# Another order for the first tiles of a fused decoder layer, and for its pooling

## What was changed

x of half 0 is loaded ahead of all weight tiles but the first, and x of half 1 is asked for when the fifth tile is in. Tile v0 alone is multiplied raw on half 0, from a buffer of its own that ScalarE fills, and g0, z0, z1, gb1 and gb2 follow on normed half 0; half 1 then goes raw through v0, g0 and z0. Tiles 4 and 5 load into slots of their own. The sigmoid of g0 on half 1 stands ahead of the evictions of z1, gb1 and gb2 on half 1. Pooling of chunks 4 to 7 stands ahead of the gating (`glu`) of chunks 4 and 5 in both passes, and the sums for the layer norm stand two groups earlier in pass 0 and one in pass 1, with 12 half taps ahead of the statistics in both passes (4 and 14 before).

```diff
+    raw = sb(A0, [128, 16, 512], BF16, "raw")
-    SUMS_AT = {0: (16, 0), 1: (15, 3)}
-    SQUARES_AT = {0: {(3, 3): (0, 1), (8, 3): (2, 3), (13, 0): (4, 5), (15, 3): (6, 7)},
-                  1: {(3, 3): (0, 1), (8, 3): (2, 3), (12, 3): (4, 5), (15, 1): (6, 7)}}
-    ROOT_AT = {0: (16, 1), 1: (16, 0)}
+    SUMS_AT, ROOT_AT = (15, 2), (15, 3)
+    SQUARES_AT = {(3, 3): (0, 1), (8, 3): (2, 3), (12, 0): (4, 5), (15, 0): (6, 7)}
...
+        ring = itertools.cycle(range(4))
         for i, (name, src) in enumerate(ahead):
-            add_tile(name, src, i % 4)
+            add_tile(name, src, i + 2 if s == 0 and i in (4, 5) else next(ring))
...
 # TensorE, pass 0
-                    for kind, t in RAW:
-                        w = arrive((kind, 0, t))
-                        held.append(w)
-                        raw_tile(kind, 0, w)
...
+                    e.wait_ge(dve_done, T.at("dve", "a0", 0, 15))
+                    ones_sum(("N1", 0, 0), accY, "act")
+                    for kind, t in RAW + NEXT:
+                        early[kind, t] = arrive((kind, 0, t))
+                        if kind == "v":
+                            raw_tile(kind, 0, early[kind, t])
+                        else:
+                            in_tile(kind, 0, t, early[kind, t], (0,))
                     for kind, t in RAW:
+                        raw_tile(kind, 1, early[kind, t])
                         if kind == "v":
+                            e.wait_ge(dve_done, T.at("dve", "a0", 1, 15))
+                            ones_sum(("N1", 0, 1), accH, "act")
...
 # ScalarE, pass 0
+            for k in range(4):
+                raw_u(k)
+            root(("N1", 0, 0), i_r[0])
+            for k in range(4, 16):
+                raw_u(k)
...
+                    raw_copy("g", sgst)
+                    for j in range(2):
+                        e.wait_ge(dve_done, T.at("dve", "g", 0, j, 1))
+                        e.activation(out=sgst[:, j, 512:1024], in_=sgst[:, j, 512:1024], func=AF.Sigmoid).then_inc(
+                            act_done, T.up("act", "gs", 0, j))
...
+                    for kind, t in NEXT:
+                        for oc in range(2):
+                            in_evict(kind, 0, 2 * t + oc, 1)
...
 # VectorE, both passes
                 taps((0, 1), 16, KCONV)
+                for j in range(4, 8):
+                    pool(j)
                 glu(4)
                 glu(5)
-                for j in range(4, 8):
-                    pool(j)
...
-                ahead = 4 if s == 0 else 14
+                ahead = 12
...
 # GpSimd and SyncE, which issue the loads
-                if i == 1:
-                    e.wait_ge(x0_in[2], 16)
-                if i == 2:
-                    e.wait_ge(x0_in[7], 16)
-                if i == 3:
-                    e.wait_ge(x1_in[1], 16)
+                if i == 0:
+                    e.wait_ge(x0_in[4], 16)
...
-            e.wait_ge(tile_in[1], 16)
+            e.wait_ge(tile_in[6], 16)
             for g in range(4):
                 e.dma_start(out=F[:, 1, 4 * g:4 * g + 4, :],
```

More of the change, by code:

```diff
@@ L1 @@
 import contextlib
+import itertools
 import numpy as np
@@ L292, in raw_tile @@
                 for k in range(16):
-                    if kind == "v" and (h == 0 or k < 8):
+                    if kind == "v" and h == 1:
                         e.wait_ge(dve_done, T.at("dve", "ux", h, k))
@@ L297, in raw_tile @@
                     for oc in range(2):
-                        inst = e.matmul(bks[oc], lhsT=w[:, k * 256 + oc * 128:k * 256 + oc * 128 + 128], rhs=U[:, h, k, :],
+                        inst = e.matmul(bks[oc], lhsT=w[:, k * 256 + oc * 128:k * 256 + oc * 128 + 128], rhs=raw[:, k, :],
                                         start=(k == 0), stop=(k == 15))
@@ L332, in in_tile_pairs @@
                         group((kind, s, 2 * t + oc, h), "act", w, 256, oc * 128, 16, lambda k: U[:, h, k, :], u_pace(s, h))
-                        if (n_gate, 2 * oc + h) == SUMS_AT[s]:
+                        if (n_gate, 2 * oc + h) == SUMS_AT:
                             ln_sums(s, 0)
@@ L342, in tensor @@
                 if s == 0:
-                    held = []
+                    early = {}
+                    e.wait_ge(dve_done, T.at("dve", "a0", 0, 15))
[6 more added lines that the diff above has]
+                            in_tile(kind, 0, t, early[kind, t], (0,))
@@ L344, in tensor @@
                     for kind, t in RAW:
-                        w = arrive((kind, 0, t))
-                        held.append(w)
-                        raw_tile(kind, 0, w)
+                        raw_tile(kind, 1, early[kind, t])
                         if kind == "v":
-                            e.wait_ge(dve_done, T.at("dve", "a0", 0, 15))
-                            ones_sum(("N1", 0, 0), accY, "act")
+                            e.wait_ge(dve_done, T.at("dve", "a0", 1, 15))
+                            ones_sum(("N1", 0, 1), accH, "act")
@@ L351, in tensor @@
                             e.wait_ge(dve_done, T.at("dve", "mss"))
                             ones_sum(("NM",), mss, "act", 7, 16)
-                    for (kind, t), w in zip(RAW, held):
-                        raw_tile(kind, 1, w)
                     e.wait_ge(dve_done, T.at("dve", "uTm"))
-                    for (kind, t), w in zip(RAW, held):
+                    for kind, t in RAW:
                         for oc in range(2):
-                            meta_group(kind, oc, w, oc * 128, oc)
+                            meta_group(kind, oc, early[kind, t], oc * 128, oc)
@@ L359, in tensor @@
                         leave((kind, 0, t))
-                    three = []
                     for kind, t in NEXT:
[L362 to L369, removed]
+                        in_tile(kind, 0, t, early[kind, t], (1,))
@@ L370, in tensor @@
                         if kind == "z":
                             for oc in range(2):
-                                meta_group("z", 2 + oc, w, oc * 128, oc)
+                                meta_group("z", 2 + oc, early[kind, t], oc * 128, oc)
                         leave((kind, 0, t))
@@ L531, in scalar, with raw_u @@
             e.wait_ge(cst_in, 16)
+            def raw_u(k):
+                e.activation(out=raw[:, k, :], in_=F[:, 0, k, :], func=AF.Copy, scale=gpm[:, k:k + 1]).then_inc(
+                    act_done, T.up("act", "ux", 0, k))
             for k in range(16):
@@ L641, in group_evict, with raw_copy, x_squares @@
                                     act_done, T.up("act", "grp", s, j, h))
-                if s == 0:
+                def raw_copy(kind, held):
+                    for j in range(2):
+                        e.wait_ge(mm_done, T.at("mm", kind, 0, j, 1))
+                        e.activation(out=held[:, j, 512:1024], in_=bank_of(kind, 0, j, 1), func=AF.Copy).then_inc(
+                            act_done, T.up("act", kind, 0, j, 1))
+                def x_squares(g):
+                    e.wait_ge(x1_in[g], 16)
+                    for k in range(4 * g, 4 * g + 4):
+                        x_square(1, k)
+                if s == 0:
+                    for kind, t in RAW[1:] + NEXT:
+                        if (kind, t) == NEXT[1]:
+                            x_squares(0)
+                        if (kind, t) == NEXT[2]:
+                            x_squares(1)
+                            x_squares(2)
+                        for oc in range(2):
+                            in_evict(kind, 0, 2 * t + oc, 0)
+                    x_squares(3)
+                    raw_copy("v", vst)
+                    root(("N1", 0, 1), i_r[1])
+                    root(("NM",), mrt, 16)
+                    raw_copy("g", sgst)
+                    for j in range(2):
+                        e.wait_ge(dve_done, T.at("dve", "g", 0, j, 1))
+                        e.activation(out=sgst[:, j, 512:1024], in_=sgst[:, j, 512:1024], func=AF.Sigmoid).then_inc(
+                            act_done, T.up("act", "gs", 0, j))
                     for kind, t in RAW:
@@ L646, in scalar @@
                             meta_evict(kind, j)
-                    for h in range(2):
-                        for kind, t in NEXT:
+                    for kind, t in NEXT:
+                        for oc in range(2):
+                            in_evict(kind, 0, 2 * t + oc, 1)
+                        if kind == "z":
                             for oc in range(2):
[L650 to L661, removed]
+                                meta_evict("z", 2 + oc)
+                            first_tap(0)
+                            first_tap(1)
                 n_gate = 2 if s == 0 else 0
@@ L671, in scalar @@
                                 at = (n_gate, 2 * oc + h)
-                                for j in SQUARES_AT[s].get(at, ()):
+                                for j in SQUARES_AT.get(at, ()):
                                     conv_square(s, 0, j)
```

(34 more changed lines are left out.)

## What the kernel has to compute

```python
u = rms_norm(h, g_pre_mix)                 # h: 16 meta tokens, then 2048 tokens of x; D = 2048
z, v, g, ga, gb = split(u @ w_in)          # widths 1024, 1024, 1024, 2048, 2048
y_a = causal_multiscale_pool(z) @ w_pool_out          # windows 2, 4, 8, 16, then a map per group
c = causal_depthwise_conv(v * sigmoid(g), w_dw)       # 31 taps over 1024 channels
y_b = silu(layer_norm(c)) @ w_conv_out
h = h + rms_norm((sigmoid(ga) * y_a + sigmoid(gb) * y_b) @ w_o)
h = h + rms_norm(relu(rms_norm(h) @ w_up) ** 2 @ w_down)
```

## The kernel as it stood

| | |
|---|---|
| time, median of 3 runs | 3136.71 us (3133.79 to 3739.32) |
| the profiled execution, its own time | 3136.07 us |
| its span, slowest core (all cores) | 3134.5 us (3127.3 to 3134.5) |
| TensorE busy, mean granted clock | 3054.4 us (97%), 0.990 |
| VectorE busy | 1626.9 us (52%) |
| ScalarE busy | 688.5 us (22%) |
| 16 DMA engines, moved in all | 372.47 MB, mean 119 GB/s |

### Profiler output for the unedited kernel

The page is one execution under the profiler, slowest core; times in us unless marked ns, Lnnn a source line. Parts: engine busy times, 40 slices in busy tenths (PEclk is TensorE's granted clock), DMA queues, the critical chain, the costliest instruction groups (busy, mean ns, idle before and its releaser), DMA issues.

```text
span 3134.5 us, 39198 instructions; the slowest of 8 cores (3127.3 to 3134.5 us)
## 1 busy us (share of the span) xinstructions
PE 3054.4 (97%) x14580; PEld 1405.4 (45%) x14580; DVE 1626.9 (52%) x2132; ACT 688.5 (22%) x1178; POOL 140.2 (4%) x269
## 2 busy tenths in 40 slices
PE   6999989999999999999999999999999999999996
PEld 2444434444444444444444444444444444444445
DVE  6599999755101332212769799977530122112238
ACT  3222221234211111001121222231431100100132
POOL 0000000010000000000000000001000000000000
PEclk9999999999999999999999999999999999999998
DMA  7799934498544654444784443256964444443434
GB/s 165 114 131 135 136 83 167 153 211 218 109 81 73 139 111 72 80 78 95 168 220 85 81 76 73 95 183 202 247 121 71 78 80 71 79 80 70 80 81 162
DMA packets 87465, 372.47 MB, mean 119 GB/s; under 512 B 7536, under 2 KB 11888, under 8 KB 55024
## 3 DMA queue, kind: packets, MB, share of 16 engines
q0 software_dynamic: 36624, 277.37, 45.8%
q1 hardware_dynamic: 50656, 92.60, 9.6%
HBM read 546.62 MB, written 50.33 MB: 190 GB/s over the span
## 4 chain that ended last, share of the span: by engine, by line
PE 81%; issue 11%; DVE 6%; DMA 2%; ACT 1%; DVEq 0%; SPq 0%; ACTq 0%; POOLq 0%
PE pb L284 79%; DVE cc L968 2%; DMA f<-x 1%; PE pb L313 1%; DVE pt L814 1%; PE pb L298 1%; DVE f L923 0%; DMA slot<-w_in 0%; PE pb L307 0%; DVE acq L814 0%; DVE acs L814 0%; DVE acq L818 0%; DVE f L814 0%; DVE cc L1030 0%; DVE e L818 0%
## 5 line engine op out<-in xcount | busy, mean ns | idle before, releaser
L284 PE MATMUL pb<-u,slot 128*128 128x512 bf16 x8512 | 1848.6, 380 | 5.5 <-DVE u L814 3.3
L284 PEld LDWEIGHTS pb<-u,slot 128*128 128x128 bf16 x8512 | 833.2, 98 | 1017.9 <-issue 23.0
L284 PE MATMUL pb<-hid,slot 128*128 128x512 bf16 (+1 forms) x4352 | 889.1, 367 | 1.8 <-DVE accH L814 1.8
L284 PEld LDWEIGHTS pb<-hid,slot 128*128 128x128 bf16 x4352 | 426.9, 98 | 463.6 <-issue 3.7
L1091 DVE TENSOR_TENSOR hid<-rs 128x512 bf16<-128x512 f32 x256 | 176.7, 691 | 822.4 <-ACT rs L725 822.2
L968 DVE SCALAR_TENSOR_TENSOR cc<-aa,cst,cc 128x1024 f32<-128x1024 bf16 (+1 forms) x600 | 593.2, 1063 | 0.2 <-ACT cc L629 0.2
L725 ACT ACTIVATE rs<-pb 128x512 f32<-128x512 f32 x256 | 152.6, 597 | 994.0 <-PE pb L284 974.2
L814 DVE TENSOR_TENSOR f<-pb,f 128x512 f32<-128x512 f32 (+1 forms) x208 | 134.8, 649 | 400.7 <-PE pb L284 400.1
L814 DVE TENSOR_TENSOR accY<-pb,accY 128x512 f32<-128x512 f32 x105 | 71.9, 685 | 87.2 <-ACT pb L703 86.6
L284 PE MATMUL pb<-pA,slot 128*128 128x512 bf16 x512 | 114.7, 379 | 0.0
L284 PE MATMUL pb<-pB,slot 128*128 128x512 bf16 x512 | 114.4, 379 | 0.0
(11 more groups left out here) (128 smaller groups left out, 1224.1 us busy)
## 6 DMA issues: line engine op xcount, KB each, us to landing
slot<-w_half POOLq DMA_DIRECT2D x64, 1024.0 KB, 6.2
slot<-w_up POOLq DMA_DIRECT2D x64, 1024.0 KB, 8.3
slot<-w_dn POOLq DMA_DIRECT2D x64, 1024.0 KB, 8.3
slot<-w_in POOLq DMA_DIRECT2D x56, 1024.0 KB, 11.7
h_keep<-f SPq DMA_DIRECT2D x4, 4096.0 KB, 16.0
out<-f SPq DMA_DIRECT2D x12, 1024.0 KB, 5.9
w_half<-w_o POOLq DMA_DIRECT2D x8, 1024.0 KB, 42.2
cc<-x SPq DMA_DIRECT2D x32, 256.0 KB, 9.2
```

Of the source, the lines that this page charges most:

```text
L284: inst = e.matmul(bk[:, 0:cols_n], lhsT=w[:, k * n + c0:k * n + c0 + 128], rhs=rhs(k), start=(k == 0), stop=(k == nk - 1))
```

## Forecast, written ahead of the run

TensorE was taken as the bound, busy 3054 of 3134 us, so only some 80 us idle could be won. Gains of 11 + 11.2 + 7.4, about 29 us, kept as 26, gave 3111 us, range 3099 to 3124.

## On the chip

Run time went down by 0.82%.

| | before | after |
|---|---|---|
| lowest of the runs | 3133.79 us | 3108.36 us |
| the profiled execution, its own time | 3136.07 us | 3111.79 us |
| its spans over the cores | 3127.3 to 3134.5 us | 3098.9 to 3110.3 us |
| TensorE's mean granted clock, core by core | 0.990 to 0.991 | 0.994 to 0.997 |

The ratio of the times is 0.9918, 95% interval [0.9898, 0.9937]: 0.8% faster, 26 us, inside 2%. In some executions the cores of one die ran at a lower clock and took longer; the ratio leaves these out, the median of all six runs (3139.82 us) is not used, and where a profile holds such cores only the others are read.

What follows compares the result with a forecast made beforehand.

Steps and rivals of the forecast that it cites:

- The first tiles: Front of pass 0: TensorE starts at about 23 us and ends the first six tiles at 121 us, gaining 11 us.
- x of half 1, which was feared to come late: Strongest opposing case: x lands 15 us late, start slips 9 us, tap chain starts no earlier; about 3150 us.
- The sums of pass 0: Layer-norm sums, pass 0: tap chain starts near 102 us, sums move up 7 us, TensorE's 11.2 us wait goes.
- The sums of pass 1: Layer-norm sums, pass 1: pooling first fills most of VectorE's 18.3 us wait for gates, so TensorE's 7.4 us go.
- The 3.6 us: Deduction from the summed gain, keeping 26 us of about 29, because pass 1's sums come a group earlier.

## Looking back

### Why the prediction was right

The prediction said 3111 us; the kernel took 3108 to 3112. The main cause: VectorE's chain of conv taps, which decides when the layer-norm sums are ready, hardly keeps TensorE waiting any more (0.7 us in all, where it was 18.6), because it starts some 30 us earlier in pass 0 (first gating at 103.5 us, not 133.6) and stops before chunk 4 in neither pass, since the pooling of chunks 4 to 7 fills that time. Both are needed. With that pooling alone put back the kernel took 3137.0 us and all of the gain was gone, though the chain started as early as in the changed kernel; with only the sigmoid of g0 and the first taps behind it put back to their late place, so that the taps start at 127 us, it took 3128.4.

Point by point:

- The first tiles. Predicted: start at 23 us, the first six tiles done at 121, 11 us won. Measured, on the slowest core, the sum of squares at 22.9 us and the first weight tile's matmuls at 26.9, after 2.0 us of waiting for that tile; done at 122.3 and 8.3 won, as medians of the cores. The 11 us were counted from the 132 us of the slowest core; the median of the cores before was 130.6. x of half 1, which was feared to come late, stopped TensorE for 0.4 us, and its sum of squares for another 0.9.
- The sums of pass 0. Predicted: the chain starts near 102 us, the sums move up less than the chain gains, so the 11.2 us wait goes. It went, but for 0.7 us, and 12.7 us were won, but this step of the argument was incomplete: it reckoned with the start of the chain alone. With pooling put back the chain started just as early and TensorE waited 11.8 us, because VectorE stood still for 10.9 us until chunk 4's gate was there. The prediction saw this stop in pass 1 alone, in whose rows it could be seen; in pass 0 of the kernel before it was hidden, as the chain started too late to meet it.
- The sums of pass 1. Predicted: 7.4 us, from pooling first. Measured: 9.6, and these come with the new pooling and sums on the old first tiles too (508.4 us for pass 1's inputs against 518.0).
- What the sum left out. It counted idle time of TensorE alone. The waits had a second price, the granted clock behind them: 0.92 in the first 130 us, 0.91 around the sums of pass 0 and 0.94 around those of pass 1 before the change, means of stretches that were in part at the lower of its two levels (1.2 of 2.4 GHz), and 1.00 in all three after it (core 5 each time). The Trainium skill states the mechanism in "TensorE: Matmul & The Clock Gate", section "HAM oscillation — how this bites in real kernels", for waits on DMA: a TensorE that waits falls back to its low clock, and the next work begins slowly. This case's trace agrees for waits on VectorE: the two pairs of sums behind the 11 us wait took 2.05 and 1.91 us, those behind 0.7 us of waiting 1.10 and 1.02. That is 1.8 us, and the two stages with the sums won 1.5 and 2.2 us more than forecast.
- What was given back. 4.0 us between the end of pass 0's inputs and its last relu, which nobody forecast. Three cores wait 2.5 to 3.7 us for a weight tile of the projections there; waits of 1.2 to 3.7 us for it show on two or three cores in every profile with the new first tiles and on none with the old ones. And on cores 0 to 3 the granted clock is 0.81 for some 15 us. Core 0, which has both, needs 1013.7 us for this stage; cores 5 and 7, which wait less than 0.4 us and keep the full clock but for 5 us on core 5, need 1006.4 and 1006.0, as the median before (1006.1).
- The total. 8.3, 12.7 and 9.6 won and 4.0 given back make 26.6 us. Predicted were 11, 11.2 and 7.4, which add up to 29.6 (put as about 29), kept as 26. That the total is right to a microsecond is luck in part: the errors of the parts cancel. The 3.6 us were taken off for the earlier sums in pass 1, where no such cost shows, since nothing waits there any more.

The parts don't add. By the lowest times, the new loads, first tiles and early sigmoid without the rest won 9.9 us, the new places of pooling and sums without the rest 6.5; together they win 25.4. On the old first tiles pooling and sums lengthened pass 0 by 5.0 us, because the late chain's gating then stands behind the pooling and TensorE waited 11.4 us for an eviction that needs it; on the new ones they shorten it by 5.8. And within the second part the place of the sums earns nothing: with it alone put back the kernel took 3105.8 us.

Left open: why the kernel with the old place of the sums is 3 to 4 us quicker than the changed one. On cores 4 to 7 of the two profiles it isn't: their median spans are 3101.6 us with the old place and 3101.2 with the new. The difference lies on cores 0 to 3, which in the changed kernel's profile have stretches at a clock of 0.81 (two of them on its slowest core, 2) and none with the old place; whether the place of the sums brings these about wasn't tried. Nor was why the new first tiles bring the wait for the weights, or which of the new loads and orders makes the 8.3 us of the first six tiles.

### What to carry to other kernels

When one engine's long in-order chain decides when another may go on, look at its start and at each place where it stops, and ask which stop comes next once the first is gone: the next one may be hidden as long as the chain is late. Put work whose inputs are there already into that place before moving the consumer; a consumer moved up by 7 us turned a remaining lateness of 5.0 us into a wait of 11.8. Move both, the start and the filling: with the chain still late, the work put ahead held up an eviction, and TensorE waited 11.4 us for that. And price a wait of TensorE with the clock of the work behind it, here 1.8 us on the sums alone.

### What the runs showed of the hardware

The clock of the changed kernel was not only at its two levels, 1.00 and 0.50 of 2.4 GHz. Core 0, 700 to 725 us, in pieces of 5 us (busy times, granted clock, DMA share, GB/s):

```profile
705.00:710.00 5.00, 5.00 (x25) 2.28 (x24) 5.00 (x9) 1.21 (x2) 0.00 (x0) 1.00 1.01 357
710.00:715.00 5.00, 5.00 (x25) 2.25 (x23) 5.00 (x9) 3.85 (x7) 0.00 (x0) 0.98 1.05 355
715.00:720.00 5.00, 5.00 (x21) 2.08 (x20) 4.20 (x8) 3.48 (x6) 0.00 (x0) 0.81 1.05 333
720.00:725.00 5.00, 5.00 (x21) 2.08 (x20) 1.17 (x2) 0.60 (x1) 0.00 (x0) 0.81 1.05 364
```

21 matmuls in 5 us instead of 25, with TensorE busy all the time and the DMA engines moving 333 to 364 GB/s. In the profile of the changed kernel with the sums alone in their old place, the same stretch of core 0 (700 to 730 us) shows a clock of 1.00 at 351 GB/s; so the transfers alone don't bring it about, and the cause stays open. What it costs can be estimated from its length: some 15 us at 0.81 give away about 3 us of work at the full clock. Cores 0 to 3 have one such stretch here, cores 2 and 3 a second near 2230 us, cores 4 and 5 one of 5 us; the mean clock of cores 0 to 3 is 0.994 to 0.996, that of the other four 0.996 to 0.997.
